# Indexer of a hybrid decoder layer: queries packed as even and odd head of 64 tokens, head sums as two 64-column products

### What is the reference?

```python
q_idx = q_idx.reshape(B, S, IDX_HEADS, IDX_DIM)            # 16 heads x 64
w_idx = w_idx * (IDX_HEADS ** -0.5 * IDX_DIM ** -0.5)       # 1/32
logits = einsum('bthd,bsd->bths', qib, k_idx)
idx_score = einsum('bth,bths->bts', wb, relu(logits))
idx_score = where(s_pos <= t_pos, idx_score, -inf)
_, sel = top_k(idx_score, 256)
```

### What was edited?

A logit step no longer takes one head for 128 queries: it takes the even and the odd head of a pair for 64 queries, so that partitions 0 to 63 of `LG` and `R` hold the even head and 64 to 127 the odd head. Step h has the head pair h // 2 and the half h % 2 of the queries. The head sums are taken every second step, for two steps at once: for each 512 keys two products with 64 columns, the first into partitions 0 to 63 of `SM`, the second into 64 to 127. Each adds the two heads of its step by a matrix `fold` (two 64x64 identities one on the other) times the signs. The weights are laid out to match by four small ACT copies.

```diff
@@ -374,7 +374,8 @@
         maskT = sb("maskT", [128, 84, 128], BF16, es)
         xr = sb("xr", [128, 4, KC, 128], BF16, es)
         R = [sb(f"R{i}", [128, 1024], BF16, es) for i in range(4)]
-        Ds = [sb(f"Dsgn{i}", [128, 16, 128], BF16, es) for i in range(2)]
+        Ds = [sb(f"Dsgn{i}", [128, 16, 64], BF16, es) for i in range(2)]
+        fold = sb("fold", [128, 64], BF16, es)
         nss, nrs = ([sb(f"{n}{i}", [128, 1], F32, es) for i in range(2)] for n in ("nss", "nrs"))
         ik_in, iw_in, iq_in, mask_out = wsem("f_ik_in"), wsem("f_iw_in"), [wsem(f"f_iq_in{i}") for i in range(2)], wsem("f_mask_out")
         g_in, kb_in, fills = sem("f_gains_in"), wsem("f_kbias_in"), sem("f_fills")
@@ -445,12 +446,13 @@
             pool.wait_ge(tp_pe, TPOS["T", 0, 1] + 1)
             wload(Wiq[0], w_in, C_IQ, 512, iq_in[0])
             wload(Wiq[1], w_in, C_IQ + 512, 512, iq_in[1])
+            pool.wait_ge(fills, 6)
             for i in range(8):
                 pool.wait_ge(prep, NBIS + 3 + 3 * i + 2)
                 if i >= 2:
                     pool.wait_ge(sum_pe, u0[i - 1])
                 for h in range(16):
-                    pool.tensor_scalar(out=Ds[i % 2][:, h, :], in0=ident[:, :], scalar1=sgnw[:, i, h:h + 1], scalar2=None,
+                    pool.tensor_scalar(out=Ds[i % 2][:, h, :], in0=fold[:, :], scalar1=sgnw[:, i, h:h + 1], scalar2=None,
                                        op0=ALU.mult).then_inc(ds_pool, 1)
                 if i == 4:
                     wload(Wh[1][:, :, :], w_in, C_HI, 512, h_w[1])
@@ -529,7 +531,7 @@
                 p = g % 4
                 if j == 0 and p == 0:
                     pe.wait_ge(iq_in[g // 4], 16)
-                    pe.wait_ge(fills, 4)
+                    pe.wait_ge(fills, 6)
                 m = proj(PJ[:, p * 128:(p + 1) * 128], lambda c: Wiq[g // 4][:, c, p * 128:(p + 1) * 128], lambda c: xr[:, 0, c, :])
                 if p == 3:
                     m.then_inc(pj_pe, 1)
@@ -545,17 +547,19 @@
                 m = pe.matmul(LG[n % 2][:, c:c + 512], qz[i % 2][:, h // 2, h % 2, :], kidxT[:, c0 + c:c0 + c + 512], start=True, stop=True)
             m.then_inc(lg_pe, 1)
 
-        def pe_sum(n):
+        def pe_sums(n):
+
             k, h = n // 16, n % 16
             i, c0, wd = units[k]
             if h == 0 and k:
                 pe.wait_ge(acc_act, k)
             if h == 0 and c0 == 0:
                 pe.wait_ge(ds_pool, 16 * (i + 1))
-            pe.wait_ge(relu_act, n + 1)
+            pe.wait_ge(relu_act, n + 2)
             for c in range(0, wd, 512):
-                m = pe.matmul(SM[:, c:c + 512], Ds[i % 2][:, h, :], R[n % 4][:, c:c + 512], start=(h == 0), stop=(h == 15))
-            if h == 15:
+                for q in range(2):
+                    m = pe.matmul(SM[64 * q:64 * q + 64, c:c + 512], Ds[i % 2][:, h + q, :], R[(n + q) % 4][:, c:c + 512], start=(h == 0), stop=(h == 14))
+            if h == 14:
                 m.then_inc(sum_pe, 1)
 
         def run_pe():
@@ -571,7 +575,8 @@
                         pe_task(k)
                     if n + 2 < N:
                         pe_logit(n + 2)
-                    pe_sum(n)
+                    if n % 2:
+                        pe_sums(n - 1)
 
         def act_norm(s):
             act.wait_ge(x_in[s % 2], 16 * (s // 2 + 1))
@@ -591,10 +596,14 @@
                 act_norm(j)
             elif kind == "W":
                 act.wait_ge(pj_pe, PPOS[k] + 1)
-                act.activation(out=w_own[:, j, :], in_=PJ[:, 0:16], func=AF.Copy, scale=1.0 / 32.0).then_inc(pj_act, 1)
+                for half in range(2):
+                    for odd in range(2):
+                        m = act.activation(out=w_own[64 * odd:64 * odd + 64, j, half:16:2], in_=PJ[64 * half:64 * half + 64, odd:16:2],
+                                           func=AF.Copy, scale=1.0 / 32.0)
+                m.then_inc(pj_act, 1)
             elif kind == "I" and g % 4 == 3:
                 act.wait_ge(pj_pe, PPOS[k] + 1)
-                act.copy(out=qz[j % 2][0:64, g - 3:g + 1, 0, :], in_=PJ[0:64, :].rearrange("p (a t) -> p a t", a=4)).then_inc(pj_act, 1)
+                act.copy(out=qz[j % 2][0:64, g - 3:g + 1, :, 0:64], in_=PJ[0:64, :].rearrange("p (a f t) -> p a f t", a=4, f=2)).then_inc(pj_act, 1)
 
         def act_acc(k):
             i, c0, wd = units[k]
@@ -650,7 +659,7 @@
                 dve.tensor_copy(out=kidxT[:, tile_of[j] * 128:(tile_of[j] + 1) * 128], in_=PJ[:, 0:128]).then_inc(pj_dve, 1)
             elif kind == "I" and g % 4 == 3:
                 dve.wait_ge(pj_pe, PPOS[k] + 1)
-                dve.tensor_copy(out=qz[j % 2][64:128, g - 3:g + 1, 1, :], in_=PJ[64:128, :].rearrange("p (a t) -> p a t", a=4)).then_inc(pj_dve, 1)
+                dve.tensor_copy(out=qz[j % 2][64:128, g - 3:g + 1, :, 64:128], in_=PJ[64:128, :].rearrange("p (a f t) -> p a f t", a=4, f=2)).then_inc(pj_dve, 1)
             elif kind == "W":
                 n = NBIS + 3 + 3 * j
                 dve.wait_ge(pj_act, ACT_N[k])
@@ -662,8 +671,11 @@
 
         def run_dve():
             for q in qz:
-                dve.memset(q[64:128, :, 0, :], 0.0).then_inc(fills, 1)
-                dve.memset(q[0:64, :, 1, :], 0.0).then_inc(fills, 1)
+                dve.memset(q[64:128, :, :, 0:64], 0.0).then_inc(fills, 1)
+                dve.memset(q[0:64, :, :, 64:128], 0.0).then_inc(fills, 1)
+            dve.wait_ge(ones_sem, 2)
+            dve.tensor_copy(out=fold[0:64, :], in_=ident[0:64, 0:64]).then_inc(fills, 1)
+            dve.tensor_copy(out=fold[64:128, :], in_=ident[64:128, 64:128]).then_inc(fills, 1)
             dve.tensor_scalar(out=tri_neg[:, :], in0=iota_i[:, :], scalar1=0.0, scalar2=NEG, op0=ALU.is_gt, op1=ALU.mult).then_inc(prep, 1)
             for k in range(NBIS + 2):
                 dve.memset(cpow[:, k:k + 1], float(2.0 ** -k)).then_inc(prep, 1)
```

### What does the profiler show before the change?

One profiled execution on the slowest core, in us unless ns is written; L12 is line 12 of the kernel. 1 busy time (PEld: TensorE's weight loads), 2 busy tenths in 40 slices (PEclk: granted clock), 3 DMA queues, 4 the chain that ended last, 5 costly groups with the idle time before them and its releaser, 6 DMA issues.

```text
span 3198.5 us, 54336 instructions; the slowest of 8 cores (3169.2 to 3198.5 us)
## 1 busy us (share of the span) xinstructions
PE 2826.2 (88%) x18232; PEld 1494.0 (47%) x18232; DVE 1556.6 (49%) x2804; ACT 1311.6 (41%) x2943; POOL 334.5 (10%) x349
## 2 busy tenths in 40 slices
PE   2666777879999999789999999897799999999999
PEld 1444433335555555446565656443444444444444
DVE  2467788527756776334333333234523525343345
ACT  2456767844444444345555555215522121111110
POOL 2211111002222222100000000000000000000000
PEclk7789999989999999899999999999999999999999
DMA  9334221363128312376536442663256363544543
GB/s 186 120 99 110 76 80 53 93 125 95 57 95 136 86 57 76 99 154 142 135 89 146 133 136 97 192 115 66 35 80 97 53 104 55 88 71 77 82 68 117
DMA packets 185818, 318.04 MB, mean 99 GB/s; under 512 B 29648, under 2 KB 130896, under 8 KB 178128
## 3 DMA queue, kind: packets, MB, share of 16 engines
q0 software_dynamic: 123904, 118.14, 26.1%
q1 hardware_dynamic: 61648, 196.43, 18.3%
HBM read 396.50 MB, written 36.18 MB: 135 GB/s over the span
## 4 chain that ended last, share of the span: by engine, by line
PE 68%; ACT 10%; DVE 9%; issue 5%; DMA 5%; POOLq 1%; SPq 0%; ACTq 0%; DVEq 0%; another core or an unknown queue 0%
PE ps L222 45%; PE ps L1312 13%; DMA Wh<-w_in 3%; PE fr_lg L545 2%; DVE A L1076 2%; DVE Wh L293 2%; PE fr_sm L557 2%; ACT R L621 2%; PE ps L1376 2%; PE ps L1363 2%; DVE X L628 1%; ACT X L581 1%; POOLq L99 1%; DMA gxk_b<-xkn 1%; DMA X<-xnTs 1%
## 5 line engine op out<-in xcount | busy, mean ns | idle before, releaser
L222 PE MATMUL ps<-Wh,Wh 128*128 128x512 bf16 x3584 | 780.3, 380 | 4.0 <-ACT Wh L1899 1.8
L222 PEld LDWEIGHTS ps<-Wh,Wh 128*128 128x128 bf16 x3584 | 350.9, 98 | 427.4 <-issue 8.6
L1312 PE MATMUL ps<-Wh,X 128*128 128x512 bf16 x2016 | 473.7, 380 | 29.2 <-DVE knp L1478 18.8
L2091 DVE TENSOR_TENSOR X<-ps,X 128x512 f32<-128x512 f32 x256 | 176.7, 691 | 474.5 <-PE ps L222 445.1
L222 PE MATMUL ps<-Wh,X 128*128 128x512 bf16 (+1 forms) x1824 | 360.5, 351 | 27.7 <-POOLq L99 15.6
L1939 ACT ACTIVATE hx<-ps 128x512 f32<-128x512 f32 x128 | 76.4, 597 | 690.3 <-PE ps L222 690.3
L621 ACT ACTIVATE R<-fr_lg,absw 128x1024 bf16<-128x1024 f32 (+1 forms) x320 | 308.4, 1031 | 54.6 <-PE fr_lg L545 52.3
L222 PE MATMUL ps<-X,Wh 128*128 128x128 bf16 (+1 forms) x2048 | 291.0, 299 | 18.6 <-ACT kk L933 18.6
L1523 DVE TENSOR_TENSOR ptm<-ptb,maskT 128x512 bf16<-128x512 bf16 x288 | 122.1, 425 | 351.6 <-ACT ptb L1450 342.0
L1312 PEld LDWEIGHTS ps<-Wh,X 128*128 128x128 bf16 x2016 | 187.2, 98 | 219.6 <-issue 36.9
L222 PEld LDWEIGHTS ps<-Wh,X 128*128 128x128 bf16 x1824 | 175.9, 98 | 177.5 <-issue 30.5
(11 more groups left out here) (226 smaller groups left out, 3113.2 us busy)
## 6 DMA issues: line engine op xcount, KB each, us to landing
X<-xnTs SPq DMA_DIRECT2D x48, 2048.0 KB, 9.2
xst<-xs SPq DMA_DIRECT2D x32, 1024.0 KB, 6.1
Wh<-w_down POOLq DMA_DIRECT2D x64, 512.0 KB, 11.6
Wh<-w_in POOLq DMA_DIRECT2D x8, 2048.0 KB, 24.9
xnTs<-xr SPq DMA_DIRECT2D x32, 512.0 KB, 6.8
Wh<-w_up POOLq DMA_DIRECT2D x8, 2048.0 KB, 25.4
Wu<-w_up POOLq DMA_DIRECT2D x8, 2048.0 KB, 25.0
Wh<-w_in POOLq DMA_DIRECT2D x12, 1024.0 KB, 23.8
```

Of the source, the lines that this page charges most:

```text
L222: i = pe.matmul(ps, lhs(c), rhs(c), start=(c == 0), stop=(c == n - 1))
L1312: m = pe.matmul(bank(G)[:, :], x[:, G % 4, c, :], w[:, c, :], start=(c == 0), stop=(c == KC - 1))
L2091: dve.tensor_tensor(out=hres[qt][:, n * 512:(n + 1) * 512], in0=ps[3 + d % 3][:, :], in1=hres[qt][:, n * 512:(n + 1) * 512], op=ALU.add).t ...
```

### What were the times without the change?

| | us |
|---|---|
| median of 3 runs | 3208.97 |
| lowest and highest run | 3204.31, 3632.03 |
| the profiled execution, its own time | 3200.09 |
| span of the profiled execution, slowest core | 3198.5 |
| spans of the 8 cores | 3169.2 to 3198.5 |
| mean granted TensorE clock of the 8 cores | 0.963 to 0.969 |
| busy in the span: PE, DVE, ACT, POOL | 2826.2, 1556.6, 1311.6, 334.5 |
| first and last head-sum product (L557) | 92.9 and 663.4 after the start |

### What was expected?

No engine alone bounds it: ACT sets the pace between tasks, while PE, DVE and ACT wait for each other around them. From about 3207 us, the stage ending some 15 us earlier gives 3193 us, range 3168 to 3216.

### Faster or slower?

The edit hardly moved the run time (+0.44%).

| | before | after |
|---|---|---|
| median, us | 3208.39 (18 runs) | 3220.01 (18 runs) |
| lowest run, us | 3201.28 | 3210.32 |
| the profiled execution, its own time, us | 3200.09 | 3210.32 |
| ratio to before | 1 | 1.0044, 95% interval 1.0031 to 1.0057 |

A forecast was written before the change was run, and what follows sets the result against it.

The forecast's parts named there:

- the first stage: The stretch between 93 and 663 us, the only part where the change was predicted to act.
- ACT sets the pace in the steps between two tasks: First stage, steps between tasks: PE needs 0.86 us a step, one ReLU on ACT 1.07 us, so ACT sets the pace.
- the two 64-column products stream together: Head sums on PE: the two column products were expected to overlap; if not, the time stays at about 3207 us.
- PE saves 62 us: Head sums on PE: overlapping products save half of 576 x 0.215 = 124 us, an estimate; nothing gained in ACT-bound steps.
- the 15 us gain: First stage: expected to end some 15 us earlier, after part of the 29 us goes over to ACT and DVE.
- chain share of the head sums: Head sums held 9.3% of 628 us in the chain of waits, 58 us; half of it is 29 us.
- The slow case: First stage: products stream one after the other, bursts make ACT wait, the clock falls; some 15 us together, 3224 us.
- the extra small copies on ACT: Three more small copies for each of 8 blocks, under 5 us of ACT, mostly off the chain.
- the granted clock falls: A PE that idles more may get less clock, 0.74 against 0.97 when busier; a few us go back that way.
- what the change leaves alone at 2,530 us: The time outside the first stage, given as 2,530 us, which was predicted to stay.

### Why was the prediction wrong?

The main cause of the slower time is the order that the pairing gives to PE. The head sums of two steps stand in one block, and where a task of PE (transposes or a projection) follows it, the next logit is late and ACT, which sets the pace between tasks, runs dry. In the traces the 54 even steps with a task, where the block stands ahead of the task, took 146.8 us instead of 136.4 (mean of the eight cores); the 43 odd steps with a task won 5 us, and the steps right after them lost as much. Experiments show it in two ways: with the new packing and 128-column sums the kernel took 0.9999 of the time before when each step had its own sum, and 1.0063 (1.0021 to 1.0105) when two were taken together; and with the change as it is, moving the tasks from even to odd steps gave 0.9998 (0.9984 to 1.0012), moving them from odd to even steps 1.0071 (1.0051 to 1.0091). The first 5 us of the stage's delay come before the moved tasks and were there with the packing alone too; their cause is open.

- That the change acts only in the first stage, and that ACT sets the pace in the steps between two tasks (PE 0.86 us, ReLU 1.07 us), was right. It should have led to the next question: PE time is worth nothing there, so only when a logit arrives counts.
- That the two 64-column products stream together was right: four of them take the time of two. That PE saves 62 us by it was too much. Going from 128-column products to 64 and back costs about 0.1 us each way, so two steps of PE take 1.51 us instead of 1.72. With 64-column sums taken singly, and so twice as many changes of width, the kernel took 1.0071 (1.0047 to 1.0094). In the change as it is these gaps are what makes the block longer than the single sum that stood ahead of a task before: around a key projection the logits were 1.98 us apart instead of 1.75. So the gaps have a part in the loss. They did no harm once the tasks were moved to odd steps, where the block stands behind the task and its logit. There are 128 pairs of steps with 1024 keys, so PE saves 128 x 0.21 = 27 us, an estimate. The Trainium skill, "TensorEngine Tiling (Array Packing)", Key Properties, says that a change of tiling mode drains the engine, while different tiles run in parallel; by that rule both the overlap and the gaps were to be expected, and the trace agrees (0.52 and 0.56 us beside 0.43).
- The step that failed is the 15 us gain, counted as half of the chain share of the head sums (29 us of 58) less what other engines take over. On core 3 the sums' share did fall, from 9.3% to 5.6% of 628 us, by 23 us, but the ReLU's rose from 9.2% to 15.6%, by 40 us, both estimates from the shares. A chain share tells what a piece costs where it stands. The change made the piece shorter and also moved it, and the moved piece delays the logits: ACT's wait for them rose by 14 us (47.9 to 62.3, mean of the cores) though PE had less work. In the mean of the cores pairing cost 13 us (3195.7 to 3209.1 with 128-column sums). Against that the column products gave back some 7 us (3209.1 to 3202.5 us); this last size is uncertain, since the two ratios' intervals overlap and the sessions differ.
- The slow case, 3224 us, named bursts of two logits and then the sums, but only with products that do not overlap. The bursts cost time though they do, so that its time lies near the measured one is luck.
- That the extra small copies on ACT cost almost nothing was not contradicted: with packing and copies alone the ratio was 0.9999 (0.9977 to 1.0021), which leaves up to 7 us open.
- That the granted clock falls was right: 0.92 to 0.85 between 92 and 600 us, mean of the cores. Part of this may not come from less work for PE: in the trace with packing and copies alone it was 0.90. The lower clock is not the main cause: with the tasks on odd steps it was still 0.87 and the time that of before, and pairing with 128-column sums was slower at 0.885. What it costs on its own stays open, as in no run did the clock alone change: zero products added to lift it brought 0.877, and a ratio of 1.0097.
- The prediction put what the change leaves alone at 2,530 us. That is what lies behind the first stage; with the 93 us ahead of it, it is 2,628 us. Nothing hangs on it.
- What the change would bring with full use of its shorter sums was not found: with the tasks on odd steps the mean of the cores was 3189.4 us against 3193.0 before, while the slowest core shows no difference.

### What carries over to other kernels?

When two pieces of work are batched to make them cheaper, look at what stands behind the batch in the same engine's order, not only at its length. If another engine sets the pace, ask when its next input arrives; a cheaper batch ahead of a long task can make it late. Here placing the tasks so that the block of sums comes behind them and their next logit, and not ahead, took back the whole loss (0.9998 of the time before), at no cost in work.

### What was not expected of the hardware?

- A 128-column product to a 64-column one and back: the next product started 0.52 to 0.53 and 0.55 to 0.56 us after the start of a group whose streaming otherwise takes 0.43 us, and its weight load started with it instead of 0.21 us ahead. With these changes twice in each step a step of PE took 1.09 us instead of 0.86.
- Two pairs of 64-column products into the two halves of the PSUM partitions, from different inputs, ran at twice the rate of 128-column ones: four in the time of two.
- The granted clock, mean over 92 to 600 us and eight cores of one execution each, was 0.92 before the change and 0.896 with the new packing and single full sums, 0.885 when the same number of products came in pairs, and 0.85 when the sums overlapped. PE's waits for ReLU from 92 to 680 us were 52.7, 57.9, 78.5 and 88.8 us. They do not tell the clock by themselves: with 64-column sums in every step they were 50.6 us at a clock of 0.89.
